# Residual loads, last scalings, pooling sums and two conditioning blocks moved in a decoder-step kernel

## The chip, the cores and the metric

The kernel runs on all 8 NeuronCores of one Trainium2 chip, four cores to a die. Every core runs the same program on its own prompt sequence and its own 16 sample rows, and no core waits for another. A run's time is the device time of the slowest core, in microseconds (us).

## The reference

One layer of a decoder step in float32 is computed for 8 prompt sequences of 2048 tokens and for 128 sample tokens, at width 1024. Cut to its order:

```
mod = silu(c) @ w_ada + b_ada                 # 9 vectors: shift, scale, gate for 3 parts
h = x*(1+sc1)+sh1;  x = LN1(alpha*x + 0.5*gt1*swiglu(h, ffn1))        # first FFN, hidden 2816
h = x*(1+sc2)+sh2;  proj = h @ w_in                                   # mixer
  conv branch: GLU, depthwise conv over 31 tokens, LN, silu, @ w_conv_out
  pool branch: trailing means over 2, 4, 8, 16 tokens minus the token, @ pool_w, *pool_scale, @ w_pool_out
  x = LN2(alpha*x + gt2 * ((sigmoid(gate_a)*y_a + sigmoid(gate_b)*y_b) @ w_out))
h = x*(1+sc3)+sh3;  y = LN3(alpha*x + 0.5*gt3*swiglu(h, ffn2))        # second FFN
```

A sample token takes its convolution and pooling history from state inputs (`state_conv`, `state_pool`), which are also returned shifted by one.

## The kernel before

Each core cuts its sequence into two groups of 1024 tokens. Group a carries the 16 sample tokens too and is 1044 columns wide (three tiles of 348), group b is 1024 wide (two tiles of 512). Activations lie with the channels on the partitions. The groups go through the stages in turn: first FFN of a, first FFN of b, mixer of a, mixer of b, second FFN of a, second FFN of b. An FFN is `ffn_in` (22 hidden chunks `j`, two matmul chains each) and then `ffn_out` (8 output chunks `oc`). The second FFN of b has `tail` in the place of `ffn_out`: its columns are split into parts of 512, 320 and 192, so that the layer norm of one part runs beside the matmuls of the next.

Every weight goes through `ring`, four slots of 128x4096 bf16 that are used strictly in turn. `wblock` issues the two halves of a block on POOL's queue; the DMA casts from float32, and its issue waits until the matmuls of the block four places back are done. All other transfers (activations, states, outputs) are issued on SP's queue, in program order.

A recorder (`Sched.add`, L103) notes for every operation the memory it reads and writes, and derives the semaphore waits. So the order on each engine is the order in which the Python code calls the helpers. Side work is threaded in by hooks: `hook(j)` or `hook(oc)` is called after a chunk, and `bg.step` advances one of the queued generators (layer norms, convolution norm, sample convolution) to its next `yield`.

What the change touches:

- `ada_block(i)` (L407) loads one of 18 blocks of `w_ada` through the ring, runs 32 small matmuls into PSUM bank 6 or 7 and adds the bias into `modT`. Blocks 14 and 15 give `sc3`, blocks 16 and 17 give `gt3`, which is first read in the second FFN's output stage. In the first FFN of b, blocks 14 to 17 are called after chunks 4, 9, 14 and 19.
- In the same stage, after chunk 8, `sample_loads` and `fold_loads` issue the loads of the pooling state (`spoolT`) and of `pool_w` into `VS`, on SP. `fold_scale` (8 VectorE operations after chunk 12) multiplies `pool_w` by `pool_scale` and writes it as bf16 to `poolw`. `sample_pool_state` (L509, after chunks 13 to 20, one of 8 channel groups each) sums the pooling history on VectorE. `fold_weight` loads `w_pool_out` into `VS` on POOL's queue: half 0 after chunk 21, half 1 in the output stage, where it overwrites the pooling state.
- `gen_sample_conv` (in `mixer`, group a only) finishes the convolution of the sample tokens between the gated matmuls: four VectorE operations fill `sbf`, eight TensorE matmuls (L900) sum over the channels, and VectorE and ScalarE finish the norm.
- `tail`: `Feed` loads the residual input (`xr2b`) of each part and chunk into slots of `XS`, two slots per part; the slot of chunk `oc` is filled again, for chunk `oc+2`, after `resid` of chunk `oc` has read it. `resid` is one VectorE operation (bank times gate plus residual); in part 3, ScalarE then makes the value and its square in bf16, and `stat_mm` sums them on TensorE. After the last chunk the layer norm of part 3 runs alone: mean and reciprocal deviation, two subtractions and two multiplications of 128x768 on VectorE, eight scalings of 128x192 on ScalarE, and two stores on SP.

Of the kernel before, what the change touches and what calls it, by code (L numbers as in the profile page):

```python
# [8 lines left out]
AF = mybir.ActivationFunctionType  # L9
ALU = mybir.AluOpType  # L10
# [3 lines left out]
KC = 8  # L14
# [171 lines left out]
def build_program():  # L186
# [50 lines left out]
    with es:  # L237
# [73 lines left out]
        def aps(*xs):  # L311
            return [x for x in xs if not isinstance(x, (int, float))]

        def act(out, in_, func, bias=0.0, scale=1.0):
            S.add("act", lambda e: e.activation(out=out, in_=in_, func=func, bias=bias, scale=scale),  # L315
                  reads=[in_] + aps(bias, scale), writes=[out])
# [8 lines left out]
        def tsc(out, in0, s1, s2, op0, op1):  # L325
            S.add("dve", lambda e: e.tensor_scalar(out=out, in0=in0, scalar1=s1, scalar2=s2, op0=op0, op1=op1),
                  reads=[in0] + aps(s1, s2), writes=[out])
# [53 lines left out]
        def pv(name, c):  # L381
            i = PV[name] * 8 + c
            return pT[:, i:i + 1]
# [25 lines left out]
        def ada_block(i):  # L409
            s = wblock(w_ada[i])  # L410
            bank = 6 + (i % 2)
            v = sl(s, KC, 512)

            def fn(e):
                ins = None
                for m in range(4):
                    for k in range(KC):
                        ins = e.matmul(ps[:, bank, m * 17:(m + 1) * 17], v[:, k, m * 128:(m + 1) * 128], cT[:, k, :],  # L418
                                       start=(k == 0), stop=(k == KC - 1))
                return ins  # L420
            S.add("pe", fn, reads=[ring[:, s, :], cT[:, :, :]], writes=[ps[:, bank, 0:68]])
            pieces = [(2 * i, 2, 0), (8 + 2 * i, 2, 34)] if i < 4 else [(4 * i, 4, 0)]
            for idx, n, o in pieces:
                src = ps[:, bank, o:o + n * 17].rearrange("p (m t) -> p m t", t=17)
                dst = modT[:, idx:idx + n, :]
                bb = baT[:, idx:idx + n].unsqueeze(2).to_broadcast([128, n, 17])
                m = idx // 8
                if m in (1, 4, 7):
                    stt(dst, src, 1.0, bb, ALU.add, ALU.add)
                elif m in gate_f:  # L430
                    stt(dst, src, gate_f[m], bb, ALU.mult, ALU.add)
                else:
                    tt(dst, src, bb, ALU.add)
# [270 lines left out]
        def mixer(g, x1name, x1src):  # L704
# [185 lines left out]
            def gen_sample_conv():  # L890
                stt(csb[:, :, :], gls[:, :, :], 1.0, cws[:, :, 30:31].to_broadcast([128, KC, SW]), ALU.mult, ALU.mult)
                tt(csb[:, :, :], csb[:, :, :], ctx[:, :, :], ALU.add)
                cpy(sbf[:, :, 0, :], csb[:, :, :])
                tt(sbf[:, :, 1, :], csb[:, :, :], csb[:, :, :], ALU.mult)
                so = ps[:, 7, 0:32]

                def fn(e):
                    ins = None
                    for c in range(KC):
                        ins = e.matmul(so, ones_bf[:, :], sbf[:, c].rearrange("p a n -> p (a n)"), start=(c == 0), stop=(c == KC - 1))  # L900
                    return ins
                S.add("pe", fn, reads=[sbf[:, :, :, :], ones_bf[:, :]], writes=[so])
                t0, t1 = ts[:, 0, :], ts[:, 1, :]
                cpy(t0, so[:, 0:16])
                tt(t1, t0, t0, ALU.mult)
                tt(t1, so[:, 16:32], t1, ALU.subtract)
                rstd_of(t1, 0)
                yield
                b3 = lambda t: t.unsqueeze(1).to_broadcast([128, KC, SW])
                p3 = lambda nm: pT[:, PV[nm] * 8:PV[nm] * 8 + 8].unsqueeze(2).to_broadcast([128, KC, SW])  # L910
                cs = csb[:, :, :]
                tt(cs, cs, b3(t0), ALU.subtract)
                tt(cs, cs, b3(t1), ALU.mult)
                tt(cs, cs, p3("cln_g"), ALU.mult)
                tt(cs, cs, p3("cln_b"), ALU.add)
                so2 = VS[:, 0:KC * g.W].rearrange("p (c n) -> p c n", n=g.W)[:, :, NP:NP + SW]
                act(so2, cs, AF.Silu)
                yield
# [38 lines left out]
        def tail(g, f, gm, src, name):  # L957
            parts = ((0, 512), (512, 320), (832, 192))
            rflat = ring[:, :, :].rearrange("p s n -> p (s n)")
            wsl = [VS[:, i * 2816:(i + 1) * 2816] for i in range(3)] + [rflat[:, i * 2816:(i + 1) * 2816] for i in range(5)]  # L960
            xsl = XS[:, :, :].rearrange("p s n -> p (s n)")
            slots = [xsl[:, i * 512:(i + 1) * 512] for i in range(6)]
            hh = h_t[g.name]
            for oc in range(KC):
                dma("pool", "wt%d" % oc, [(wsl[oc], ffn_out_w[f][oc])], [], [wsl[oc]], max_dma_last_dim=8192)
            feeds = [Feed(g, src, name, list(range(KC)), c0, n, [t[:, 0:n] for t in slots[2 * i:2 * i + 2]], "xt%d" % i)
                     for i, (c0, n) in enumerate(parts)]
            for fd in feeds:
                fd.fill()
            c0, n = parts[2]  # L970
            p6, p7 = ps[:, 6, 0:n], ps[:, 7, 0:n]

            def stat_mm(c):
                def fn(e):
                    e.matmul(p6, ones_bf[:, :], hh[:, c, c0:c0 + n], start=(c == 0), stop=(c == KC - 1))
                    return e.matmul(p7, ones_bf[:, :], h_t["a"][:, c, c0:c0 + n], start=(c == 0), stop=(c == KC - 1))
                S.add("pe", fn, reads=[hh[:, c, c0:c0 + n], h_t["a"][:, c, c0:c0 + n], ones_bf[:, :]], writes=[p6, p7])

            for part, (r0, rn) in enumerate(parts):
                feed = feeds[part]  # L980
                for oc in range(KC):
                    v = wsl[oc].rearrange("p (k n) -> p k n", n=128)
                    bk = 3 * (oc % 2) + part if part < 2 else (2, 5, 0, 3, 1, 4)[oc % 6]
                    mm([(ps[:, bk, 0:rn], r0, rn)], lambda k, v=v: v[:, k, :], lambda k: hid(g, k), FC)
                    resid(g, ps[:, bk:bk + 1, 0:rn], None, oc, gm, feed.got[oc], r0, rn, sums=part < 2)
                    feed.load()
                    if part == 2 and oc > 1:
                        stat_mm(oc - 2)
                    bg.step(1 if part < 2 else 2)
                bg.drain()  # L990
                if part < 2:
                    bg.add(gen_ln(g, "ln3_g", "ln3_b", None, y_d[g.name], "y_" + g.name, [(r0, rn)]))
            stat_mm(KC - 2)
            stat_mm(KC - 1)
            finish_stats(p6, p7, mean_sb[:, c0:c0 + n], rstd_sb[:, c0:c0 + n])
            rstd_of(rstd_sb[:, c0:c0 + n], 1)
            V3 = VB[:, 0:KC * NP].rearrange("p (c n) -> p c n", n=NP)[:, :, c0:c0 + n]
            b4 = lambda a: a[:, c0:c0 + n].unsqueeze(1).to_broadcast([128, 4, n])
            vs = [V3[:, 0:4, :], V3[:, 4:8, :]]
            for v in vs:  # L1000
                tt(v, v, b4(mean_sb), ALU.subtract)
            for i, v in enumerate(vs):
                tt(v, v, b4(rstd_sb), ALU.mult)
                for c in range(4 * i, 4 * i + 4):
                    act(V3[:, c, :], V3[:, c, :], AF.Identity, bias=pv("ln3_b", c), scale=pv("ln3_g", c))
                dma("sp", "yp%d" % i, [(y_d[g.name][4 * i:4 * i + 4, :, c0:c0 + n].rearrange("c p n -> p c n"), v)], [v], [dk("y_b", i)])

        setup()
# [26 lines left out]
        spl = []  # L1035
        bg.add(gen_ln(GA, "ln1_g", "ln1_b", 3, xr_d["a", 1], "xr1a"))

        def hook_f1in_b(j):
            bg.step(1)
            if j < 8:  # L1040
                sample_conv_state(scv, j)
            if j == 8:
                spl.append(sample_loads(spoolT, 240))
                fold_loads()
            if j in (4, 9, 14, 19):
                ada_block(14 + (j - 4) // 5)
            if j == 12:
                fold_scale()
            if 13 <= j < 21:
                sample_pool_state(spl[0], j - 13)  # L1050
            if j == 21:
                fold_weight(0)

# [28 lines left out]

        def hook_f2in_a(j):
            bg.step(1)
            if j == 16:
                shift_state()

# [156 lines left out]
```

How the kernel before makes its waits and increments, by code:

```python
    def emit(self, eng, handle, prog_sems, dma_sems):  # L144
        waited = {}
        for op in self.ops[eng]:
            need = {}
            for d in op.deps:
                if d.dma_sem is not None:
                    key, val, sem = ("dma", d.dma_sem), d.dma_val, dma_sems[d.dma_sem]
                else:
                    if d.eng == "pe" and eng == "pe":
                        continue
                    key, val, sem = ("eng", d.eng), d.count, prog_sems[d.eng]
                if waited.get(key, 0) < val:
                    waited[key] = val
                    need[key] = (sem, val)
            for sem, val in need.values():
                handle.wait_ge(sem, val)
            ins = op.fn(handle)
            if op.marked:
                ins.then_inc(prog_sems[eng], 1)
# [137 lines left out]
            def fn(e):  # L300
                ins = None
                for (dst, src) in pairs:
                    ins = e.dma_start(out=dst, in_=src, **kw)
                    ins.then_inc(SEMS[sem], 16)
                return ins
# [813 lines left out]
            @block.sync  # L1119
            def _(e):
                S.emit("sp", e, prog_sems, SEMS)
                for n, total in S.dma_counts.items():
                    e.wait_ge(SEMS[n], total)
```

## Time and profile before

| | before |
|---|---|
| runs shown | 1579.66, 1827.35, 1730.4 us (median 1730.4) |
| profiled execution | 1571.29 us |
| span of its slowest core (core 5) | 1569.7 us; cores 1556.7 to 1569.7 |
| TensorE matmul, weight load | 94%, 55% of the span |
| VectorE, ScalarE, GpSimd | 44%, 30%, 9% |
| mean granted TensorE clock | 0.992 to 0.995 of 2.4 GHz |
| DMA | 227 MB per core, 145 GB/s |

The profile is of one execution, and each core has its own trace; times in it are us from the start of that core's span. The span is 1.6 us shorter than the execution's device time. A busy share is that of issued instructions, so TensorE at 94% says how seldom it waits and not how near it is to its peak.

### The profile page before, as it was taken

How to read it: one execution, taken by the hardware profiler on the slowest of the kernel's cores; microseconds unless marked ns; L12 is line 12 of the kernel's file. 1: busy time of each engine (PE TensorE's matmuls, PEld its weight loads, DVE VectorE, ACT ScalarE, POOL GpSimd, SP SyncE). 2: the span in 40 equal slices, each digit the busy share in tenths (PEclk: the TensorE clock that was granted, in tenths of full speed). 3: DMA queues.
4: the chain of work that ended last, by engine and by line, in shares of the span. 5: the costliest groups of instructions: out<-in, count | busy, mean ns of one | idle time of the engine just before them, and what ended most of it. 6: DMA issues, size and time to landing. Idle time of an engine off the chain costs nothing.

```text
span 1569.7 us, 24460 instructions; the slowest of 8 cores (1556.7 to 1569.7 us)
## 1 busy us (share of the span) xinstructions
PE 1479.4 (94%) x9258; PEld 856.3 (55%) x9258; DVE 688.6 (44%) x935; ACT 472.9 (30%) x688; POOL 133.9 (9%) x253
## 2 busy tenths in 40 slices
PE   0799999999899999999999999999999999999995
PEld 0466666544344457765664564445666665444454
DVE  1223323565222465972377687237431134441255
ACT  0011112253112264672127456113531111421124
POOL 2011111000110000000000000000000010000000
PEclk9999999999999999999999999999999999999998
DMA  9989999869977868635386964457586465584522
GB/s 185 180 141 196 196 215 186 167 110 190 186 137 145 144 155 232 182 72 131 55 174 143 243 182 105 97 104 154 118 178 131 74 132 97 111 170 84 113 70 99
DMA packets 94980, 227.03 MB, mean 145 GB/s; under 512 B 10848, under 2 KB 36192, under 8 KB 94688
## 3 DMA queue, kind: packets, MB, share of 16 engines
q0 software_dynamic: 37136, 124.11, 48.6%
q1 hardware_dynamic: 57728, 101.36, 20.9%
q8 instruction: 75, 1.23, 0.3%
q14 instruction: 41, 0.34, 0.1%
HBM read 299.64 MB, written 40.11 MB: 216 GB/s over the span
## 4 chain that ended last, share of the span: by engine, by line
PE 84%; DMA 9%; DVE 3%; ACT 2%; issue 2%; SPq 0%; DVEq 0%; ACTq 0%; POOL 0%; POOLq 0%
PE ps L354 78%; PE ps L769 4%; DMA VS<-pool_w 3%; DMA ring<-ffn_w_in 2%; DMA VS<-R 2%; DMA XS<-tp_dr 1%; DMA ring<-w_ada 1%; DVE VB L322 1%; PE ps L418 1%; DVE hA L319 1%; ACT L315 1%; ACT scr L315 0%; PE ps L544 0%; ACT rstd_sb L315 0%; ACT VB L315 0%
## 5 line engine op out<-in xcount | busy, mean ns | idle before, releaser
L354 PE MATMUL ps<-hA,ring 128*128 128x348 bf16 x3072 | 467.2, 312 | 8.1 <-DMA ring<-ffn_w_in 3.6
L354 PE MATMUL ps<-hB,ring 128*128 128x512 bf16 x2048 | 450.9, 380 | 10.0 <-DVE mpv L513 5.3
L354 PE MATMUL ps<-R,ring 128*128 128x348 bf16 (+3 forms) x2378 | 398.7, 327 | 0.0
L354 PEld LDWEIGHTS ps<-hA,ring 128*128 128x128 bf16 x3072 | 298.1, 97 | 170.1 <-issue 9.6
L354 PEld LDWEIGHTS ps<-hB,ring 128*128 128x128 bf16 x2048 | 200.0, 98 | 250.6 <-issue 15.7
L315 ACT ACTIVATE scr<-ps 128x1044 f32<-128x1044 f32 (+1 forms) x136 | 140.3, 1032 | 633.8 <-PE ps L354 629.8
L354 PEld LDWEIGHTS ps<-R,ring 128*128 128x128 bf16 x2378 | 229.3, 97 | 163.1 <-issue 0.2
L319 DVE TENSOR_TENSOR R<-ps,scr 128x1024 bf16<-128x1024 f32 (+2 forms) x112 | 128.8, 1156 | 429.9 <-PE ps L354 387.0
L315 ACT ACTIVATE scr<-VB 128x1044 f32<-128x1044 f32 (+3 forms) x56 | 51.5, 919 | 296.8 <-DVE VB L322 121.1
L322 DVE SCALAR_TENSOR_TENSOR VB<-ps,modT,XS 128x1024 f32<-128x1024 f32 (+4 forms) x56 | 55.1, 983 | 97.1 <-PE ps L354 94.1
L303 POOL DMA_DIRECT2D ring<-ffn_w_in x88 | 46.6, 531 | 470.8 <-PE ps L354 440.2
L319 DVE TENSOR_TENSOR VB<-VB,mean_sb 128x512 f32<-128x512 f32 (+4 forms) x90 | 82.2, 914 | 0.0
L322 DVE SCALAR_TENSOR_TENSOR VB<-VB,pT,rstd_sb 128x1044 f32<-128x1044 f32 (+3 forms) x56 | 62.3, 1112 | 10.2 <-ACT rstd_sb L315 4.4
L315 ACT ACTIVATE VB<-VB,pT 128x1044 f32<-128x1044 f32 (+4 forms) x64 | 59.7, 944 | 12.5 <-DVE VB L322 7.5
L354 PE MATMUL ps<-VS,ring 128*128 128x348 bf16 (+1 forms) x320 | 58.7, 337 | 0.0
L319 DVE TENSOR_TENSOR R<-R 128x518 f32<-128x518 f32 (+6 forms) x68 | 51.3, 789 | 15.8 <-ACT R L315 7.5
L418 PE MATMUL ps<-cT,ring 128*128 128x17 bf16 x576 | 17.4, 172 | 42.5 <-DMA ring<-w_ada 42.5
L303 POOL DMA_DIRECT2D ring<-w_in x40 | 21.1, 528 | 408.9 <-PE ps L354 401.6
L769 PE MATMUL ps<-VS,XS 128*128 128x256 bf16 x432 | 50.4, 273 | 3.2 <-DMA XS<-tp_dr 3.2
L303 POOL DMA_DIRECT2D ring<-ffn_w_out x53 | 28.9, 547 | 282.3 <-PE ps L354 264.6
L322 DVE SCALAR_TENSOR_TENSOR scr<-scr,ps 128x1044 f32<-128x1044 f32 (+1 forms) x16 | 19.7, 1232 | 73.7 <-PE ps L354 73.7
L319 DVE TENSOR_TENSOR ts<-ps,modT 128x16 f32<-128x16 f32 x24 | 4.2, 174 | 108.1 <-PE ps L354 108.1
(121 smaller groups left out, 802.7 us busy)
## 6 DMA issues: line engine op xcount, KB each, us to landing
ring<-ffn_w_in POOLq DMA_DIRECT2D x88, 512.0 KB, 10.0
ring<-w_in POOLq DMA_DIRECT2D x40, 512.0 KB, 7.5
ring<-w_ada POOLq DMA_DIRECT2D x36, 512.0 KB, 15.8
ring<-ffn_w_out POOLq DMA_DIRECT2D x48, 352.0 KB, 6.3
XS<-tp_dr SPq DMA_DIRECT2D x48, 288.0 KB, 4.5
tp_dr<-VS SPq DMA_DIRECT2D x32, 288.0 KB, 15.5
XS<-x_b SPq DMA_DIRECT2D x16, 512.0 KB, 9.8
VS<-R SPq DMA_DIRECT2D x128, 64.0 KB, 5.6
```

What stands on the lines that cost most here:

```text
L303: ins = e.dma_start(out=dst, in_=src, **kw)
L315: S.add("act", lambda e: e.activation(out=out, in_=in_, func=func, bias=bias, scale=scale), reads=[in_] + aps(bias, scale), writes=[out])
L319: S.add(eng, lambda e: e.tensor_tensor(out=out, in0=in0, in1=in1, op=op), reads=[in0, in1], writes=[out])
L322: S.add("dve", lambda e: e.scalar_tensor_tensor(out=out, in0=in0, scalar=scalar, in1=in1, op0=op0, op1=op1), reads=[in0, in1] + aps(scalar ...
L354: ins = e.matmul(o, lt, rt[:, c0:c0 + n], start=(i == 0), stop=(i == nk - 1))
L418: ins = e.matmul(ps[:, bank, m * 17:(m + 1) * 17], v[:, k, m * 128:(m + 1) * 128], cT[:, k, :], start=(k == 0), stop=(k == KC - 1))
L769: ins = e.matmul(ps[:, bk, t * NM:(t + 1) * NM], toep[gi % NTOEP][:, d * 128:(d + 1) * 128], GP[:, gi, GHAL - d:GHAL - d + NM], start=(d = ...
```

## The change

Five edits:

1. In `gen_sample_conv`, a `yield` between the VectorE operations that fill `sbf` and the matmuls that read it: the rest of the generator moves on by one step.
2. In `tail`, `XS` is cut by the widths of the parts: two slots of 512, two of 320 and seven of 192. Seven of the eight residual inputs of part 3 are loaded before the first part starts, the eighth into the first slot that comes free.
3. In `tail`, the last scalings of the odd chunks go to VectorE as `tensor_scalar` (multiply, add) and those of the even chunks stay on ScalarE.
4. In the first FFN of b, ada blocks 14 and 15 are called after chunks 3 and 18, and blocks 16 and 17 move to the second FFN of a, after chunks 4 and 9.
5. `sample_pool_state` runs after chunks 14 to 21.

```diff
@@ gen_sample_conv
                 so = ps[:, 7, 0:32]
+                yield
@@ tail
-            slots = [xsl[:, i * 512:(i + 1) * 512] for i in range(6)]
+            slots = [[xsl[:, 0:512], xsl[:, 512:1024]], [xsl[:, 1024:1344], xsl[:, 1344:1664]], [xsl[:, 1664 + 192 * i:1856 + 192 * i] for i in range(7)]]
...
-            feeds = [Feed(g, src, name, list(range(KC)), c0, n, [t[:, 0:n] for t in slots[2 * i:2 * i + 2]], "xt%d" % i)
+            feeds = [Feed(g, src, name, list(range(KC)), c0, n, [t[:, 0:n] for t in slots[i]], "xt%d" % i)
                      for i, (c0, n) in enumerate(parts)]
...
                 for c in range(4 * i, 4 * i + 4):
-                    act(V3[:, c, :], V3[:, c, :], AF.Identity, bias=pv("ln3_b", c), scale=pv("ln3_g", c))
+                    if c % 2:
+                        tsc(V3[:, c, :], V3[:, c, :], pv("ln3_g", c), pv("ln3_b", c), ALU.mult, ALU.add)
+                    else:
+                        act(V3[:, c, :], V3[:, c, :], AF.Identity, bias=pv("ln3_b", c), scale=pv("ln3_g", c))
@@ hook_f1in_b
-            if j in (4, 9, 14, 19):
-                ada_block(14 + (j - 4) // 5)
+            if j in (3, 18):
+                ada_block(14 + j // 18)
             if j == 12:
                 fold_scale()
-            if 13 <= j < 21:
-                sample_pool_state(spl[0], j - 13)
+            if j >= 14:
+                sample_pool_state(spl[0], j - 14)
@@ hook_f2in_a
+            if j in (4, 9):
+                ada_block(16 + j // 9)
```

## Rows read from the trace of the kernel before

**Rows 1.** Page, busy us (share of span) and instructions, by engine.

```profile
PE 1479.4 (94%) x9258; PEld 856.3 (55%) x9258; DVE 688.6 (44%) x935; ACT 472.9 (30%) x688; POOL 133.9 (9%) x253
```

**Rows 2.** Cores: span and mean granted clock.

```profile
core 3: 1567.4 us, clock 0.993
...
core 5: 1569.7 us, clock 0.992
core 6: 1562.8 us, clock 0.994
```

**Rows 3.** TensorE's waits, core 5: us in total, times, longest.

```profile
PE ps L418 <- DMA ring<-w_ada: 42.5, 4, 15.6
...
PE ps L354 <- DVE mpv L513: 5.3, 1, 5.3
...
PE ps L900 <- DVE sbf L319: 2.8, 1, 2.8
```

**Rows 4.** Timeline, core 5: start, us, instruction [idle before <-releaser].

```profile
401.26 2.19 DVE L326 TENSOR_SCALAR poolw<-VS,pT 128x256 bf16<-128x256 f32 x8 [10.40 <-DMA VS<-pool_w]
403.37 1.22 DVE L319 TENSOR_TENSOR R<-ps,scr 128x1024 bf16<-128x1024 f32 x1
...
404.73 5.51 PE L354 MATMUL ps<-hB,ring 128*128 128x512 bf16 x16 [5.27 <-DVE mpv L513]
410.07 0.96 PE L418 MATMUL ps<-cT,ring 128*128 128x17 bf16 x32
...
410.89 34.69 PE L354 MATMUL ps<-hB,ring 128*128 128x512 bf16 x160
```

**Rows 5.** Stretch 402 to 404: busy us by engine, granted clock, DMA share, GB/s.

```profile
402.00:404.00 2.00, 0.00 (x0) 0.00 (x0) 2.00 (x7) 0.00 (x0) 0.00 (x0) 0.50 1.04 241
```

**Rows 6.** DMA issues of 355 to 405: count, KB each, median us to landing.

```profile
VS<-pool_w SPq DMA_DIRECT2D x1, 1024.0 KB, 40.6
ring<-w_ada POOLq DMA_DIRECT2D x2, 512.0 KB, 23.8
```

**Rows 7.** DMA queues of 360 to 375: packets, MB, share of 16 engines.

```profile
q0 software_dynamic: 390, 1.42, 65.5%
q1 hardware_dynamic: 843, 1.34, 34.1%
```

**Rows 8.** The software queue over the whole span, same columns.

```profile
q0 software_dynamic: 37136, 124.11, 48.6%
```

**Rows 9.** POOL's queue, core 5, first and second FFN.

```profile
368.90 1.06 POOL L303 DMA_DIRECT2D ring<-w_ada  x2 [0.27 <-PE ps L354]
...
455.56 0.71 POOL L303 DMA_DIRECT2D VS<-w_pool_out  x1 [7.59 <-DVE mpv L515]
...
1151.24 0.53 POOL L303 DMA_DIRECT2D ring<-ffn_w_in  x1 [11.94 <-PE ps L354]
...
1165.49 0.53 POOL L303 DMA_DIRECT2D ring<-ffn_w_in  x1 [11.94 <-PE ps L354]
```

**Rows 10.** Timeline of the sample convolution's matmuls, core 5.

```profile
709.14 0.37 PE L900 MATMUL ps<-sbf,ones_bf 128*128 128x32 bf16 x8 [2.82 <-DVE sbf L319]
709.35 5.19 PE L354 MATMUL ps<-hA,ring 128*128 128x348 bf16 x24
```

**Rows 11.** The 24 matmuls behind them on core 0.

```profile
698.99 3.72 PE L354 MATMUL ps<-hA,ring 128*128 128x348 bf16 x24
```

**Rows 12.** The same 24 matmuls on core 3.

```profile
702.54 6.55 PE L354 MATMUL ps<-hA,ring 128*128 128x348 bf16 x24
```

**Rows 13.** Timeline of the end, core 5.

```profile
1551.66 1.98 PE L354 MATMUL ps<-R,ring 128*128 128x192 bf16 x22
...
1555.48 0.42 DVE L322 SCALAR_TENSOR_TENSOR VB<-ps,modT,XS 128x192 f32<-128x192 f32 x1 [0.80 <-DMA XS<-xr2b]
...
1559.83 1.82 DVE L319 TENSOR_TENSOR VB<-VB,rstd_sb 128x768 f32<-128x768 f32 x2
1560.88 3.61 ACT L315 ACTIVATE VB<-VB,pT 128x192 f32<-128x192 f32 x8 [1.69 <-DVE VB L319]
```

## The prediction

> **What bounds it now.** I read the page first: TensorE is busy 94% of the span [rows 1], so what can be won is among its idle 1569.7 - 1479.4 = 90.3 us and in matmuls at half clock. The table of cores is next, since the time is that of the slowest core: core 5 ends at 1569.7, core 3 at 1567.4, core 6 at 1562.8 [rows 2]. What is won on core 5 alone stops counting after 2.3 us, and each gain has to be asked whether every core has it.
>
> TensorE's own waits then name the places [rows 3]. The largest, 42.5 us for the first ada blocks at the start, is not touched. Two others are. The 5.3 us put down to `mpv` lie in the first FFN of b; the 2.8 us on `sbf` are the sample convolution in the mixer of a. The end of the span, where VectorE waits for residual inputs, is the third place.
>
> In the timeline of the first place [rows 4], VectorE stood 10.40 us for `pool_w` before `fold_scale`; then come 2.19 us of `fold_scale` and 1.22 us of the product that empties the bank which TensorE needs, from 403.37 to 404.59. TensorE starts at 404.73, so it was ready at 404.73 - 5.27 = 399.46. The pooling sum behind that product is named as the releaser, but the product alone sets the start. The next 16 matmuls took 5.51 us, where 160 of them at the full clock took 34.69, or 3.47 for 16. The stretch 402 to 404 shows TensorE idle and the granted clock at 0.50, 1.2 GHz [rows 5]. So the late load costs core 5 5.27 + 2.04 = 7.3 us.
>
> **Ada blocks and the load (edit 4).** `pool_w` took 40.6 us to land [rows 6]; it ends near 401.2. Meanwhile the software queue (the weights) held 65.5% of the DMA engines and SP's queue 34.1% [rows 7]. An ada block is two halves of 512 KB, 1.05 MB. The software queue spent 48.6% of 1569.7 us on 124.11 MB [rows 8], so a block is worth 1.05 / 124.11 x 763 = 6.5 us of all engines. VectorE began to wait at 401.26 - 10.40 = 390.86. Counted by the ring's order (each refill waits for the block four places back), the old kernel issues seven blocks in the five block times before that, two of them ada, one of these at 368.90 [rows 9]. The new one issues six, all of the FFN's, because the next FFN blocks move up into the freed places. So one block's time, 6.5 us, is what I take; the ends are 0 and 13 us (both blocks). With 6.5 the load lands at 394.7, `fold_scale` and the product end by 398.3, before the 399.46 at which TensorE asks. VectorE still waits some 4 us, TensorE no longer. On cores whose load landed in time TensorE shows no wait in its place, so nothing is late next. Gain on core 5: 7.3 us; on cores 3 and 6, where this stall is absent, 0.
>
> That SP's load speeds up at all supposes that the software queue runs empty in between. The Trainium skill ("DMA: Bandwidth & Descriptors", Queues, rings and completion order) says each DMA engine takes turns, packet by packet, among the queues that have work. By that rule, a block taken from a queue that stays full frees nothing for SP, the load lands as before, and the 7.3 us are 0; the shares above agree with turns being taken. The new order issues one block about every 14 us and each needs 6.5, so I expect gaps; the case where there are none is the first rival.
>
> The blocks themselves move without gain: 32 matmuls of 0.96 us [rows 4] leave one stage and enter another, twice, as do two small VectorE additions. Their four DMA issues join POOL's queue in the second FFN of a. There the refills come 14.25 us apart (1151.24 and 1165.49) [rows 9] and a block is asked for three places later, 42.8 us after its issue; with an ada block among the four slots this is two places, 28.5 us. In the crowded stretch an ada half took 23.8 us [rows 6]. 28.5 covers it, so I cost it at 0; if the cover is gone, the price is the second rival's.
>
> **Pooling sums (edit 5).** They run one chunk on, beside other work of VectorE: 0. Behind the last sum stands `fold_weight` half 1 on POOL's queue, which already waits 7.59 us for it [rows 9] and now a chunk longer, about 7 us more; the weight blocks queued behind it are those of output chunks 3 and on. They are asked for after three output chunks' matmuls, tens of us later, so 0, at worst one late block of a few us.
>
> **Sample convolution (edit 1).** TensorE waits 2.82 us for `sbf`, and then 24 matmuls take 5.19 us [rows 10] against 3.72 on core 0 [rows 11] and 6.55 on core 3 [rows 12]: after the same wait the clock falls on some cores and not on others. With the extra step, a gated chain of those 24 matmuls (3.72 us) stands between the VectorE work and its reader, more than the 2.82. Behind the reader, ScalarE and VectorE finish the norm one chain later; the bank they could hold up is asked for two chains on. Gain: 2.82 + 1.47 = 4.3 us on core 5, 2.82 + 2.83 = 5.6 on core 3, 2.8 on core 6, where I count no lost clock. Bounds: 0, if the matmuls meet a new wait of the same length, and 5.6.
>
> **Residual inputs (edit 2).** The last matmuls of core 5 end at 1551.66 + 1.98 = 1553.64, but their residual step starts at 1555.48, released by a load [rows 13]. With seven inputs loaded in front and the eighth issued after the part's first chunk, the step starts some 0.1 us after the bank: gain 1.7 us. SP issues five more loads ahead of the tail, where its queue has nothing urgent, and five fewer among the stores inside it: 0. What is late next is TensorE itself. Ends: 0 and 1.8.
>
> **Last scalings (edit 3).** From 1559.83, two multiplications take 1.82 us, and eight scalings end at 1560.88 + 3.61 = 1564.49: 4.66 us in all [rows 13]. Now VectorE does a multiplication (0.91), two scalings, a multiplication, two scalings. Its scaling of 128x192 has no row; the nearest is `fold_scale`, 2.19 / 8 = 0.27 for 128x256 [rows 4], and an upper bound is a residual step, 0.42. I take 0.27. Then the second multiplication ends at 0.91 + 0.55 + 0.91 = 2.37, and ScalarE's last pair 0.1 + 2 x 0.45 later, 3.4 after the start. Gain 4.66 - 3.4 = 1.26, say 1.2; at 0.42 it is 0.95, and if the first store sets the end, 0.9. Both tail edits are on every core: 2.9 us.
>
> **Sum.** Core 5: 1569.7 - 7.3 - 4.3 - 2.9 = 1555.2. Core 3: 1567.4 - 5.6 - 2.9 = 1558.9. Core 6: 1562.8 - 2.8 - 2.9 = 1557.1. Core 3 sets the end; with the 1571.29 - 1569.7 = 1.6 us around the span the forecast is 1560.5, **1561 us**, 0.7% under the profiled execution. Its own range is 1554 to 1569: the low end has core 3 lose another clock stall elsewhere less, the high end is the forecast plus the 8.4 us by which the lowest of the runs shown (1579.66) stands over the profiled one.
>
> The median of the runs shown, 1730.4, is 159.1 us above the profiled execution. No row of this trace says what filled that, and no step of the change touches it, so the sum cannot include it; but a time put beside that median may carry it.
>
> **The rivals.**
> 1. *The load stays late.* If the software queue never empties, core 5 keeps its 7.3 us: 1569.7 - 7.2 + 1.6 = 1564. For it: the DMA engines are shared 65.5 to 34.1 while the load waits. Against: six blocks in the place of seven, and spaced. 0.10.
> 2. *Slower: the ring of the second FFN runs dry.* Two ada blocks shorten the lead from 42.8 to 28.5 us, beside the norm's stores and the state copy of chunk 16. If a block there needed the 40.6 us of `pool_w`, TensorE would wait 12.1 us and lose 2.0 to the clock: 1560.5 + 14.1 = 1575, and with the two blocks that are refilled together both late, 1589. It turns slower than before at a landing of about 37.3 us (8.8 us of wait and 2.0 of clock eat the 10.8 gained). Against: landings of 23.8 in the most crowded stretch. 0.05.
> 3. *Nothing that shows.* Waits of the mixer, which differ from core to core, fall where the old ones were, and some core still ends near 1569.7: 1571. 0.05.
> 4. *The gap of the runs shown.* The change does as forecast, but the time on record carries an addition such as separates 1571.29 from the runs shown: 1561 + 159 = 1720, with a wide spread (8 to 256 us over the profiled execution). 0.34.
>
> The forecast has the remaining 0.46.
>
> **How the numbers follow.** Two per cent, 31 us, is about what a measurement of this kernel can tell from no change. Cases 1 to 3 and the forecast (0.66) lie between 1554 and 1589, all within it. Of the fourth case I give 0.09 to faster, 0.18 to within and 0.07 to slower, for a comparison that the spread disturbs. That makes 0.09, 0.84 and 0.07. The range runs from 1553, below the forecast's own, to 1745, which takes in the added gap with 25 us above it; some 0.14 of the fourth case's 0.34 lies beyond, and 0.03 below and elsewhere.
>
> **What would show it.** The wait on `mpv` after `fold_scale` gone on cores like 5, with `pool_w` landing in under 35 us; no TensorE wait at the sample convolution's matmuls, and 24 matmuls of 3.72 us behind them; the last residual step released by TensorE; the last stores some 3.4 us after the first multiplication; no TensorE wait on `ring` in the second FFN of a. It would be wrong if a load or ring wait of more than 8 us appears there, or if the cores' ends don't close up towards 1559.

## The result, and the profile after

| | before | after |
|---|---|---|
| median of 9 runs each, interleaved | 1582.58 us | 1568.78 us |
| range of the 9 runs | 1571.87 to 1827.35 | 1566.63 to 1572.53 |
| profiled execution | 1571.29 us | 1569.88 us |
| slowest core of it | core 5, 1569.7 us | core 2, 1568.3 us |

The ratio of the comparable runs (six before, up to 1583.1 us, mean 1577.3; all nine after, mean 1569.0) is 0.9947, with a 95% interval of 0.9923 to 0.9971: faster by half a per cent, within 2%. The forecast was 1561 us. Where the granted clock of one die was clearly below 0.99, that run's time and that die's cores are left out here and in what follows.

The page has nearly the same busy rows as [rows 1]. The gain doesn't show in them, and 71 matmuls missing from the records after (9187 for 9258) are part of TensorE's 3.4 us.

```profile
PE 1476.0 (94%) x9187; PEld 856.5 (55%) x9258; DVE 690.2 (44%) x939; ACT 470.8 (30%) x684; POOL 133.9 (9%) x253
```

The cores (span and mean granted clock, as in [rows 2]) did not close up towards 1559: their ends lie between 1559.1 and 1568.3.

```profile
core 1: 1559.1 us, clock 0.994
core 2: 1568.3 us, clock 0.994
...
core 5: 1567.3 us, clock 0.992
```

TensorE's waits on core 5 (us in total, times, longest) show both sides of the account. The rows on `mpv` and `sbf` of [rows 3] are gone. In their place stand two waits on VectorE that had 2.6 and 1.2 us before and now have 4.0 each.

```profile
PE ps L418 <- DMA ring<-w_ada: 43.3, 4, 15.7
...
PE ps L354 <- DVE gls L319: 4.0, 1, 4.0
PE ps L354 <- DVE ts L319: 4.0, 1, 4.0
```

**Edit 4.** Transfers issued between 355 and 405 on core 5 (count, KB each, us to landing): `pool_w` lands in 18.0 us where it took 40.6 [rows 6].

```profile
ring<-w_ada POOLq DMA_DIRECT2D x2, 512.0 KB, 10.3
...
VS<-pool_w SPq DMA_DIRECT2D x1, 1024.0 KB, 18.0
```

In the timeline, `fold_scale` starts at 391.33 with no wait ahead of it (401.26 in [rows 4]), and the product behind it waits only for its matmuls.

```profile
391.33 2.19 DVE L326 TENSOR_SCALAR poolw<-VS,pT 128x256 bf16<-128x256 f32 x8
...
396.72 1.23 DVE L319 TENSOR_TENSOR R<-ps,scr 128x1024 bf16<-128x1024 f32 x1 [3.20 <-PE ps L354]
```

**Edit 5.** On POOL's queue `fold_weight` waits 15.24 us (7.59 in [rows 9]), and nobody waits for it. The refills of the second FFN still come 14.25 us apart.

```profile
454.87 0.71 POOL L303 DMA_DIRECT2D VS<-w_pool_out  x1 [15.24 <-DVE mpv L515]
...
1165.38 0.53 POOL L303 DMA_DIRECT2D ring<-ffn_w_in  x1 [11.43 <-PE ps L354]
...
1179.63 0.53 POOL L303 DMA_DIRECT2D ring<-ffn_w_in  x1 [11.94 <-PE ps L354]
```

**Edit 1.** The sample convolution's matmuls start without a wait, and the 24 behind them take 3.71 us where [rows 10] had 5.19.

```profile
704.02 0.35 PE L901 MATMUL ps<-sbf,ones_bf 128*128 128x32 bf16 x8
704.22 3.71 PE L354 MATMUL ps<-R,ring 128*128 128x348 bf16 x24
```

**Edits 2 and 3.** The end of core 5, beside [rows 13]: the last residual step is released by TensorE, 0.17 us after the last matmuls end (1.84 before). From the first multiplication to the last ScalarE scaling are 1560.75 + 0.98 - 1558.06 = 3.67 us, where it took 4.66.

```profile
1551.55 1.98 PE L354 MATMUL ps<-R,ring 128*128 128x192 bf16 x22
...
1553.70 0.42 DVE L322 SCALAR_TENSOR_TENSOR VB<-ps,modT,XS 128x192 f32<-128x192 f32 x1 [1.46 <-PE ps L354]
...
1558.06 0.95 DVE L319 TENSOR_TENSOR VB<-VB,rstd_sb 128x768 f32<-128x768 f32 x1
1559.11 0.98 ACT L315 ACTIVATE VB<-VB,pT 128x192 f32<-128x192 f32 x2 [1.69 <-DVE VB L319]
1559.12 0.67 DVE L326 TENSOR_SCALAR VB<-VB,pT 128x192 f32<-128x192 f32 x2
...
1560.75 0.98 ACT L315 ACTIVATE VB<-VB,pT 128x192 f32<-128x192 f32 x2 [0.66 <-DVE VB L319]
```

**By stage.** The next table is worked out from the two traces: a stage lasts from its first weight load to the first of the next stage, found by counting weight loads. Stages not named differ by at most 0.1 us, but for the start and the first FFN of a (+0.8 and +1.2 in the mean), where no edit lies.

| us | core 5 before | after | mean of 8 before | after | difference |
|---|---|---|---|---|---|
| first FFN of b, input | 164.9 | 155.1 | 159.5 | 155.1 | -4.4 |
| mixer of a, gated chains | 120.0 | 115.6 | 119.7 | 115.8 | -4.0 |
| second FFN of a, input | 158.9 | 160.5 | 158.9 | 160.5 | +1.6 |
| tail (all three parts) | 100.0 | 97.6 | 99.9 | 97.6 | -2.3 |
| mixers, GLU and convolution (four stages) | 247.9 | 258.2 | 247.8 | 255.0 | +7.2 |

All edited places gained what was forecast for them or nearly so, together 9.1 us in the mean, and the GLU and convolution stages of the two mixers, which no edit touches, took 7.2 back in this pair of executions. With the start and the first FFN of a, the mean span of the eight cores did not fall between these two executions: 1563.8 us before, 1564.1 after.

What happens in those four stages is seen in the mixer of b on core 5. There the GLU product on VectorE waits for `VS<-R`, the move of an earlier product out of one of two staging buffers, on SP's queue. Before, this cost TensorE 1.25 us:

```profile
865.84 1.23 DVE L319 TENSOR_TENSOR R<-ps,scr 128x1024 bf16<-128x1024 f32 x1 [2.52 <-DMA VS<-R]
867.31 9.01 PE L354 MATMUL ps<-hB,ring 128*128 128x512 bf16 x41 [1.25 <-DVE ts L319]
```

After, the wait on the same move is 5.23 us, TensorE loses 3.95, and its next 35 matmuls take 10.44 where 41 took 9.01.

```profile
858.39 1.23 DVE L319 TENSOR_TENSOR R<-ps,scr 128x1024 bf16<-128x1024 f32 x1 [5.23 <-DMA VS<-R]
859.86 10.44 PE L354 MATMUL ps<-hB,ring 128*128 128x512 bf16 x35 [3.95 <-DVE ts L319]
```

The stretches 850 to 855, 860 to 868 and 868 to 872 of the same core (busy us by engine, granted clock, DMA share, GB/s) show a granted clock of 1.00, 0.66 and 1.00: part of the middle one ran at 1.2 GHz, after TensorE had stood.

```profile
860.00:868.00 8.00, 8.00 (x26) 3.04 (x25) 4.25 (x9) 2.40 (x2) 0.00 (x0) 0.66 1.07 224
868.00:872.00 4.00, 4.00 (x20) 1.84 (x19) 0.12 (x1) 1.14 (x2) 1.13 (x3) 1.00 1.01 258
850.00:855.00 5.00, 5.00 (x25) 2.27 (x24) 2.95 (x5) 4.18 (x5) 0.00 (x0) 1.00 1.04 279
```

The awaited move is a set of four that SP issued, in the changed kernel, in 2.67 us from 840.18 on, behind two stores of the layer norm's result (`xr2a`).

```profile
840.18 2.67 SPq L303 DMA_DIRECT2D VS<-R  x4
```

It was late in landing and not in being issued. Its moves landed 16.5 us after their issue, about when the stores in front of them did (issues of 837 to 843.5: count, KB each, median us to landing):

```profile
xr2a<-VB SPq DMA_DIRECT2D x2, 522.0 KB, 18.4
VS<-R SPq DMA_DIRECT2D x4, 64.0 KB, 16.5
```

In the kernel before, the same set took 11.9 us (issues of 846 to 853):

```profile
xr2a<-VB SPq DMA_DIRECT2D x2, 522.0 KB, 14.8
VS<-R SPq DMA_DIRECT2D x4, 64.0 KB, 11.9
```

So this wait hangs on how soon transfers land, and one late set costs TensorE a wait and then matmuls at a lower clock.

### The profile page after: what moved, and what is told of

It reads as the page before. It is cut to its first block, busy times and chain, and to the rows that moved or that the text cites. A ratio compares the mean times of both kernels' runs of the same rounds, so it can differ in the third digit from the quotient of the medians.

```text
span 1568.3 us, 24385 instructions; the slowest of 8 cores (1559.1 to 1568.3 us)
## 1 busy us (share of the span) xinstructions
PE 1476.0 (94%) x9187; PEld 856.5 (55%) x9258; DVE 690.2 (44%) x939; ACT 470.8 (30%) x684; POOL 133.9 (9%) x253
## 4 chain that ended last, share of the span: by engine, by line
PE 83%; DMA 9%; DVE 3%; issue 2%; ACT 2%; SPq 0%; POOL 0%; DVEq 0%; ACTq 0%; POOLq 0%
PE ps L354 77%; PE ps L769 4%; DMA ring<-ffn_w_in 3%; DMA ring<-w_ada 2%; DMA VS<-R 2%; DVE VB L322 1%; DMA cwv<-tp_dr 1%; PE ps L418 1%; DMA XS<-xr1a 1%; DMA XS<-tp_dr 1%; DVE hA L319 1%; ACT L315 0%; PE ps L544 0%; DVE VB L319 0%; ACT scr L315 0%
## 5 line engine op out<-in xcount | busy, mean ns | idle before, releaser
L354 PE MATMUL ps<-hB,ring 128*128 128x512 bf16 x2000 | 445.2, 380 | 9.0 <-ACT scr L315 2.9
## 6 DMA issues: line engine op xcount, KB each, us to landing
ring<-w_ada POOLq DMA_DIRECT2D x36, 512.0 KB, 16.5
XS<-x_b SPq DMA_DIRECT2D x16, 512.0 KB, 10.8
```

Source lines behind the costliest of these rows:

```text
L354: ins = e.matmul(o, lt, rt[:, c0:c0 + n], start=(i == 0), stop=(i == nk - 1))
```

## The experiments

Theory 1 (called theory B in the first four texts, where theory A is chance): in the kernel before, the late `pool_w` load holds back one core of a pair (cores 0 and 1, 2 and 3, 4 and 5, 6 and 7), so that many partners reach the mixers 6 to 11 us apart. With edit 4 nobody is held back, partners run in step and disturb each other's transfers in these stages. Rivals: any pause ahead of the mixers lets loads run ahead; or edit 5 or the order of VectorE's and ScalarE's work makes them longer.

The quoted texts were put down before each run. The first four kernels shared a chip: both kernels again, edits 1 to 3 alone, edits 4 and 5 alone.

```
# added lines alone, cut
# only_mixer_tail: before, with edits 1 to 3        # only_ada_pool: before, with edits 4 and 5
+                yield                              +            if j in (3, 18):
+            slots = [[xsl[:, 0:512], ...           +                ada_block(14 + j // 18)
+                    if c % 2:                      +            if j >= 14:
+                        tsc(V3[:, c, :], ...       +                sample_pool_state(spl[0], j - 14)
                                                    +            if j in (4, 9):
                                                    +                ada_block(16 + j // 9)
```

> The kernel before, unchanged, run again for the wander of its cores. Theory A (chance): each core's span moves by some 4 us from run to run in the mixers' GLU and convolution stages, whatever the kernel; ratio 1.000, the eight spans again from about 1556 to 1570 or more but on other cores, and a core's two GLU and two convolution stages together take anything from 242 to 258 us. Theory B (the change made the cores meet): these four stages stay near the 248 us (mean of the cores) of the first profile of this kernel, against 255 in the changed one.

> Edits 1 to 3 alone (sample convolution's extra step, residual slots, scalings on two engines). Both theories: the gated stage of the mixer of a 116 us on every core (before 118.5 to 121.4), the tail 97.6 (before 99.5 to 100.2), no TensorE wait on sbf; the wait for pool_w stays on some cores (up to 5.4 us and up to 2 us of clock). Theory A: mean core span 6 us below the kernel before, ratio 0.996. Theory B: the cores are still set apart by the wait for pool_w, the mixers' GLU and convolution stages stay near 248 us and the ratio is 0.994 or better, the whole gain.

> Edits 4 and 5 alone (two ada blocks in the second FFN of a, pooling sums one chunk on). Both: the first FFN's input stage of b takes 155.1 us on every core (before 157.5, and 159 to 165 on three cores), the second FFN's of a 160.5 (before 158.9); pool_w lands in 16 to 20 us (before 19.5 to 40.6). Theory A: mean core span 2.8 us below the kernel before, ratio 0.998. Theory B: the cores enter the mixers together, whose GLU and convolution stages take 255 us in place of 248; ratio 1.000 to 1.003.

> The changed kernel again. Theory A: ratio 0.994 to 0.996, mean core span 1562 with the GLU and convolution stages of the mixers anywhere from 242 to 258 us a core, mean below the first profile's 255. Theory B: the same ratio, but these stages again at 254 to 256 in the mean.

Ratios to before: 0.9992 (0.9975 to 1.0009) for the kernel before itself, 0.9946 (0.9925 to 0.9967) for edits 1 to 3, 0.9983 (0.9968 to 0.9999) for edits 4 and 5, 0.9967 (0.9948 to 0.9985) for the changed kernel. So the gain comes from edits 1 to 3. Edits 4 and 5 take at most 0.3% off the slowest core, and on top of the others they show nothing.

The finer numbers of the texts held in part. The four stages took 246.4 us in the kernel before, near theory B's 248, but 251.5 in the changed kernel and 251.8 with edits 4 and 5, short of its 254 to 256 and 255. The ratio with edits 4 and 5 is nearer theory A's 0.998, while their mean core span lies 1.6 us above that of the kernel before (1567.4 to 1565.8), where A had 2.8 below.

Then edits 4 and 5 apart, and once more edits 1 to 3 beside the changed kernel, in one session on another chip.

```
# only_ada                                  # only_pool
-            if j in (4, 9, 14, 19):        -            if 13 <= j < 21:
+            if j in (3, 18):               +            if j >= 14:
...                                         ...
+            if j in (4, 9):
+                ada_block(16 + j // 9)
```

> The kernel before with the two ada blocks moved (edit 4) and nothing else. Theory 1 (cores in step hold each other up): pool_w lands within 22 us and TensorE does not wait for it on any core, the first FFN of b takes 155 us everywhere, the partners enter the mixer of a within 3 us, the four GLU and convolution stages take 250 to 255 us in the mean, and the mean core span is within 3 us of before although cores 1 and 5 no longer stall: ratio 0.997 to 1.000. Rival (these stages are longer because of the pooling sums' new place, edit 5): the stages stay at 246 to 248 us, the mean span falls by 2 to 4 us, the ratio is 0.993 to 0.996.

> The kernel before with the pooling sums one chunk on (edit 5) and nothing else. Theory 1: pool_w stays late on some cores (28 to 45 us), the first FFN of b keeps its 157.5 to 166 us, partners enter the mixer up to 11 us apart, the four stages take 245 to 249 us, ratio 0.998 to 1.001. Rival (edit 5 makes the stages longer): the four stages take 250 to 255 us and the ratio is 1.002 to 1.004.

> The kernel before with edits 1 to 3 alone, beside the changed kernel on the same chip, to see whether leaving out edits 4 and 5 beats both kernels. Theory 1: ratio to before 0.993 to 0.997 and the same as the changed kernel's within 0.002, because what edit 4 wins on the stalled cores the mixers take back; four stages 244 to 248 us here. If edit 4 were a gain of 7 us on the core that sets the end, the changed kernel would be lower by 0.004.

> The changed kernel again, for the comparison with edits 1 to 3 alone in one session. Theory 1: ratio to before 0.994 to 0.998, four stages 250 to 255 us, spread of the cores (slowest less mean) 5 to 7 us where edits 1 to 3 alone have 7 to 9.

Edit 4 alone gave 0.9993 (0.9969 to 1.0017), edit 5 alone 1.0005 (0.9978 to 1.0033), the changed kernel 0.9953 (0.9930 to 0.9977). For edits 1 to 3 alone too few runs were comparable for a ratio. Their mean core span was 1558.5 us over seven dies (1559.7 with an eighth, one core of which had a granted clock of 0.988), against 1561.3 for the changed kernel (24 dies) and 1565.7 before (50). In their profiled execution, read on cores 4 to 7, the four stages took 246.3 us.

The table sets the profiled executions beside the runs. The gap is that of partners at the start of the mixer of a, mean of the pairs; "slowest less mean" is by how much a run's slowest core exceeds the mean of its eight.

| kernel | first FFN of b, input | gap of partners | four GLU and convolution stages | mean core span (runs) | slowest less mean |
|---|---|---|---|---|---|
| before (its runs: first session) | 157.5 to 164.9 | 4.6 | 247.8 | 1565.8 (24) | 8.4 |
| same_before | 157.5 to 166.5 | 8.0 | 246.4 | 1565.2 (10) | 8.3 |
| only_pool | 157.6 to 165.7 | 9.4 | 245.6 | 1565.2 (9) | 9.3 |
| only_mixer_tail | 157.5 to 166.0 | 5.4 | 246.7 | 1558.2 (6) | 7.6 |
| only_ada | 155.1 | 2.1 | 250.8 | 1567.6 (9) | 5.0 |
| only_ada_pool | 155.1 | 1.6 | 251.8 | 1567.4 (10) | 4.7 |
| after | 155.1 | 1.2 | 255.0 | 1562.4 (9) | 5.0 |
| same_after | 155.1 | 1.8 | 251.5 | 1561.9 (10) | 6.5 |
| after_again | 155.1 | 2.2 | 250.6 | 1561.3 (12) | 5.1 |

The five executions with edit 4 have 250.6 to 255.0 us in these stages, the four without it 245.6 to 247.8, and edit 5 alone belongs to the second set. The rival that blames edit 5 falls. Edit 4 shortens the first FFN of b by 4.4 us in the mean (first two traces) and puts 1.6 into the second FFN of a; the four stages add 5.3 (mean of the five executions less mean of the four). The mean span therefore doesn't fall: with edit 4 alone it is 1.8 us above the kernel before (1567.6 to 1565.8 in their session), the slowest core stands 5.0 over the mean in place of 8.6 there, and it ends where it did.

The kernel with edit 5 alone shows the pairs best. On core 1 (timeline) VectorE stands 11.54 us for `pool_w` and TensorE 6.42:

```profile
404.29 2.19 DVE L326 TENSOR_SCALAR poolw<-VS,pT 128x256 bf16<-128x256 f32 x8 [11.54 <-DMA VS<-pool_w]
...
407.76 4.54 PE L354 MATMUL ps<-hB,ring 128*128 128x512 bf16 x13 [6.42 <-DVE R L319]
```

On its partner, core 0 of the same execution, there is no wait:

```profile
391.29 2.19 DVE L326 TENSOR_SCALAR poolw<-VS,pT 128x256 bf16<-128x256 f32 x8
...
394.83 8.58 PE L354 MATMUL ps<-hB,ring 128*128 128x512 bf16 x39
```

The load took 41.6 us on core 1 and 27.1 on core 0, and so in every pair: 40.3 and 16.4, 40.5 and 20.1, 39.6 and 22.6. In the mixers the held core 1 took 246.8 us and core 0, which had no pause, 241.6. A pause that lets loads run ahead would have helped core 1.

Each core's times count from its own start, so a gap of partners supposes that they start together. A later kernel (no_mats_b) speaks for it, if a fall of the clock strikes both at once: in its stretch 842 to 847.5 (columns as above; cores 0, 1, 2 and 3 in this order) the granted clock of both cores of the first pair is 0.81, and from 1510 to 1522 it is that of both cores of the second.

```profile
842.00:847.50 5.50, 5.50 (x23) 2.27 (x22) 3.40 (x5) 4.87 (x5) 0.00 (x0) 0.81 1.04 133
842.00:847.50 5.50, 5.50 (x22) 2.28 (x21) 5.08 (x10) 4.39 (x5) 0.00 (x0) 0.81 1.04 223
842.00:847.50 5.50, 5.50 (x27) 2.52 (x26) 5.19 (x8) 4.45 (x5) 0.00 (x0) 1.00 0.98 161
842.00:847.50 5.50, 5.50 (x28) 2.49 (x26) 5.18 (x7) 4.61 (x4) 0.00 (x0) 1.00 1.05 246
```

How the starts of different pairs lie to each other no trace shows. Whether it costs anything to be in step with a core of another pair is therefore open.

Over the 40 pairs of the table's profiled executions and of the next two kernels' (cores 0 to 3 of these), the 26 with a gap up to 3 us average 251.6 us in these stages (standard deviation 2.2), the 11 with a gap over 6 us 246.0 (2.5). The correlation is -0.77. Most of the pairs that are far apart belong to kernels without edit 4, so gap and kernel go together in these numbers. In the four executions without edit 4, the three pairs up to 3 us average 249.1 and the ten over 6 us 245.6. With edit 4, the 23 close pairs average 251.9 and the one that is 7.3 apart took 249.8. So among kernels alike in edit 4 some 3.5 us go with the gap, on three close pairs only, and the rest of the 5.3 has no shown cause.

The two cores of a pair don't pay alike. In all 40 pairs the core that reached the mixer of a later had the longer GLU stage in both mixers (the two together 124.3 us in the mean, against 117.1). The earlier core's stayed at 116.4 to 118.7 whatever the gap. Closer pairs (up to 3 us, against over 6) are longer in the later core's GLU stages (125.3, 121.9) and in the convolution stages of the earlier core (132.4, 127.7) and the later (128.3, 125.5).

Core 0 in the mixer of a (transfers issued in its GLU and convolution stages; same columns as above), in step in the changed kernel:

```profile
DMA packets 12668, 23.43 MB, mean 187 GB/s; under 512 B 1408, under 2 KB 5760, under 8 KB 12656
...
ring<-w_in POOLq DMA_DIRECT2D x9, 512.0 KB, 9.3
xr1b<-VB SPq DMA_DIRECT2D x8, 512.0 KB, 12.2
```

and out of step, with edit 5 alone: the same 23.4 MB, weights 1.4 us sooner and stores 2.4. Core 0 is the later of its pair in the first and the earlier in the second; on core 1, where it is the other way round, weights came 0.7 us sooner and stores 1.9.

```profile
DMA packets 12674, 23.45 MB, mean 195 GB/s; under 512 B 1408, under 2 KB 5760, under 8 KB 12662
...
ring<-w_in POOLq DMA_DIRECT2D x9, 512.0 KB, 7.9
xr1b<-VB SPq DMA_DIRECT2D x8, 512.0 KB, 9.8
```

Four more kernels are read on cores 0 to 3. The first gives every core the same pause:

```
             if j == 12:
                 fold_scale()
+                for _ in range(36):
+                    mset(sbf[:, :, :, :], 0.0)
```

> The changed kernel with 36 writes of a small buffer added on VectorE right behind fold_scale: the product behind them empties its bank some 8 us later, on every core alike, about as late as the slow pool_w load made it on cores 1 and 5 before. Both theories: the first FFN of b takes 162 to 166 us on all eight cores in place of 155. Theory 1 (cores that share memory and run in step hold each other up in the GLU and convolution stages of the mixers): the pause sets nobody apart, the two cores of a pair enter the mixer of a within 3 us of each other, these four stages still take 251 to 255 us in the mean, the mean core span is 1569 to 1573 and the ratio to before 1.001 to 1.004. Theory 2 (any pause ahead of the mixers lets loads run ahead, and that is why the old kernel's mixers were shorter): the four stages take 245 to 248 us, the mean span is 1563 to 1566, the ratio 0.996 to 0.999.

TensorE waited 11.1 us on all eight cores; on core 0:

```profile
410.84 24.35 PE L354 MATMUL ps<-hB,ring 128*128 128x512 bf16 x102 [11.12 <-DVE R L319]
```

The pause came out longer than meant, since each write took 0.46 us with its own wait, and the first FFN of b took 167.7 to 169.3 us. Partners stayed within 1.5 us, and the four stages took 251.7 us in the mean. Theory 1 said 251 to 255, the other 245 to 248: a pause as such gives nothing back. The mean span was 1574.5, above the expected 1569 to 1573, by the longer pause.

The second makes `pool_w` late by other means:

```
             if j == 8:
                 spl.append(sample_loads(spoolT, 240))
+                shift_state()
                 fold_loads()
...
-            if j == 16:
-                shift_state()
```

> The changed kernel with the copy of the state caches (shift_state, 2.75 MB on SP's queue) issued just ahead of the pool_w load of the first FFN of b, not in the second FFN of a. Both theories: pool_w lands late again (30 to 50 us on some or all cores), with TensorE waits ahead of the pooling fold. Theory 1 (step of the pair): on pairs whose cores leave this stage 6 us or more apart the four GLU and convolution stages take 243 to 248 us, on pairs within 3 us 250 to 256. If all eight wait alike, the time is 1575 to 1580; if the lateness differs from core to core, the mean span comes to within 2 us of the changed kernel's own, since what is lost ahead comes back behind. Theory 2 (run-ahead by a pause): 244 to 248 us on every core that waited over 4 us, whatever its partner did.

The load took 32.7 to 36.6 us on all eight cores, but only core 2 waited long (first FFN of b 160.9 us, the others 156.6 to 157.1). Its pair, 7.3 us apart, took 249.8 us; the other, 2.7 apart, 252.4. The order is as in theory 1, but 249.8 lies outside its 243 to 248. With two pairs this decides nothing. The ratio was 0.9979 (0.9945 to 1.0013).

The last two take transfers out of the mixer of b, in the changed kernel and in edits 1 to 3 alone:

```
             def tload(gi):
-                if gi < NG:
+                if gi < (NG if first else NTOEP):
```

> The changed kernel without 25 of the 32 loads of convolution matrices in the mixer of b (its convolution uses the first seven over and over, so b's outputs are left out of the comparison): 7.4 MB less per core in the GLU and convolution stages of that mixer; matmuls and everything else unchanged. Theory 1 (these stages are longer when the cores of a pair ask for memory together): the two stages of the mixer of b fall from 125 to 129 us to 119 to 122 on all cores, and differ from core to core by under 2 us; the mixer of a keeps its 124 to 127. Rival (the longer stages come from VectorE or ScalarE, whose work has been put in another order): the two stages stay within 1 us of 126.

> The kernel before with the edits to the sample convolution and the last part (edits 1 to 3) alone, so with the late pool_w load and cores that go apart, and again without 25 of the 32 loads of convolution matrices in the mixer of b (its outputs left out in the same way). Theory 1: without the loads it no longer matters whether the pair is in step, so the two stages of the mixer of b take the same 119 to 122 us as in no_mats_b, within 1 us, where with the loads they differ by 2.6 us in the mean (123.8 and 126.4). Rival (order of the engines' work): the 2.6 us stay.

The two stages of that mixer took 121.4 us in the mean (118.4 to 124.0) in the changed kernel and 120.5 (117.9 to 125.4) in the other, against 123.0 to 131.7 on the cores of the changed kernel in its two first traces; the mixer of a in no_mats_b kept 123.3 to 126.7. Both ratios were 0.9916 (0.9878 to 0.9954 and 0.9888 to 0.9943). So transfers lengthen these stages, and the rival by which they stay near 126 us falls. The two kernels differ by 0.9 us now. With four cores each and spreads of 5.6 and 7.5 us, 2.6 can't be excluded, so the last text's question, whether being in step still matters without the loads, stays open. The spread was larger than expected: TensorE still waited on core 0 of the changed kernel, by the way of VectorE that was shown above:

```profile
PE ps L354 <- DVE ts L319: 4.6, 3, 3.0
PE ps L642 <- DVE VS L330: 1.3, 1, 1.3
```

A version without edits 4 and 5 is not shown to beat the changed kernel: its mean core is some 3 us shorter, but its cores lie further apart, and the slowest ends alike (0.9946, intervals overlapping with 0.9947, 0.9967 and 0.9953).

## Why the prediction was right in its parts and wrong in its sum

**The load.** The direction was right, the size too small: one block's 6.5 us was taken, with bounds of 0 and 13, and the load landed 22.6 us sooner (18.0 for 40.6). The first rival, no change in the load, falls: in 360 to 375 on core 5 SP's queue now has the larger share and moves 2.45 MB where it moved 1.34 (packets, MB, share of 16 engines; 34.1 and 65.5% in [rows 7]).

```profile
q1 hardware_dynamic: 1326, 2.45, 62.8%
q0 software_dynamic: 204, 0.70, 38.5%
```

The turn-taking rule ("DMA: Bandwidth & Descriptors", Queues, rings and completion order, in the Trainium skill) is not contradicted: it frees bandwidth as soon as one queue has nothing to do, and the software queue moved 0.70 MB here where it moved 1.42.

**The wait for it.** Core 5 was to gain 7.3 us, and its first FFN of b shortened by 9.8. On cores without the wait (cores 0, 2 and 3) the same stage fell by 2.4, from 157.5 to 155.1, for the two ada blocks that left it, so the wait itself was worth 7.4. Right. The blocks cost 1.6 in the second FFN of a; TensorE waits for no weight block there on any core, so the ring did not run dry and the second rival falls.

**Sample convolution.** Forecast 4.3 us on core 5 and 5.6 on core 3; the stage shortened by 4.4 on core 5, 5.8 on core 3 (121.4 to 115.6) and 4.0 in the mean. Right.

**The last part.** Forecast 2.9 us, measured 2.3 to 2.4. The residual input gave its 1.7. The scalings were priced at 0.27 us by [rows 4]; two of them took 0.67, so 0.34 each, and the multiplications with them gave 0.99 in place of 1.2. That is 2.7 at the last scaling; some 0.3 were lost again behind it, before the end of the span, and what took them is open.

**Pooling sums.** Forecast 0; the wait on POOL grew by 7.65 us, and edit 5 alone is 1.0005.

**What failed.** Two steps. The first is the sentence "On cores whose load landed in time TensorE shows no wait in its place, so nothing is late next". It looked at the place of the wait alone. What was late next lay 130 us and more further on: without the wait the partners run in step, and the GLU and convolution stages cost some 5 us more. That edit 4 lengthens them is shown; that it does so by bringing partners into step is inferred from the pairs, and accounts for some 3.5 of the 5. The trace of before had the hint: its pairs that were 1.1 and 2.0 us apart took 248.9 and 250.3 us there, those 7.4 and 7.8 apart 247.0 and 245.0. The third rival named this outcome, waits of the mixer that fall where the old ones were, but priced it at 1571 and gave it 0.05 with no mechanism.

The second is "Core 3 sets the end", a sum taken off the cores of one execution. Which core ends last changes from run to run (cores 5 and 0 in the two profiled executions of the kernel before, 2 and 4 in the first two of the changed one), and 1571.29 was at the low edge: the 24 comparable runs of the kernel before in the first session have a median of 1575.2, 3.9 us higher. Taken off the mean core, edits 1 to 3 are the 7.6 us that were measured alone (1565.8 to 1558.2), and edit 4 is nothing. The forecast took 10.8 us off 1571.29 (to 1560.5), of which 3.6 were for edit 4 (its first rival, without them, stands at 1564). Without these the fall is 7.2 us, or 0.46%, and with them 0.69%. The interval of 0.29 to 0.77% holds both, so it is edit 4 measured alone that decides.

In the means of the comparable runs, the time after is 8.5 us above the forecast sum (1569.0 to 1560.5). Of these 6.0 lie in the start, 1577.3 in place of 1571.29, and 2.4 in the fall, 8.4 in place of 10.8.

**The upper end** of the range, from the gap between the runs shown and the profiled execution, was not needed, and the fourth rival, which had 0.34, falls: all nine runs after lie between 1566.63 and 1572.53. Their median stands at the very top of the forecast's own range, 1554 to 1569. It lies inside only by the 8.4 us that were put on because of the runs shown. The sum gave no reason for them, so that is luck.

## What to carry to other kernels

Before a stall is counted as gained, ask what the stall did for others: here a wait on one core of a pair kept the partners apart, and with the wait removed the next stages, which wait for transfers, lost as much. Where cores run alone and the slowest sets the time, judge an edit by the mean core span and by the spread over several executions, not by the ends of the cores in one. Waits that every core has at the same place (edits 1 to 3) are the ones whose removal arrives at the end.

## What the runs showed of the hardware

- In the kernel with edit 5 alone, `pool_w` was late on one core of each pair: 39.6 to 41.6 us on one and 16.4 to 27.1 on its partner. With the state copy in front of it, it was late on all eight (32.7 to 36.6).
- Close partners took 3.5 us longer (249.1 to 245.6, without edit 4) in stages that move some 190 GB/s per core, far below what the same stretch reaches in bursts (406 GB/s in a fortieth of it, core 0 of the changed kernel). The Trainium skill ("HBM Reference", Specifications (TRN2)) says that the two cores of a pair share one memory's bandwidth and advises to measure transfer-bound changes with both at work. The runs agree in that a core's time goes with its partner's place. That memory, and not another part which partners share, is the cause was not shown, and no kernel here set partners apart on purpose.
- One late set of four moves of 64 KB was enough: 5.23 us on VectorE became 3.95 on TensorE and then 35 matmuls in 10.44 us, 0.30 each, where 41 had taken 0.22 each.
- Small writes of VectorE to the same buffer, one behind another, came every 0.46 us though each took 0.27; the rest was a wait of 0.19 for the one before.
